# A routing stage with query weights and keys multiplied with each other first

## The chip, the cores and the metric

One core of a Trainium2 chip runs the whole program in one launch. The metric is the device time in microseconds (us), the median of several runs. The engines are named as in the profile: PE (TensorE, matrix products), PEld (its weight loads), DVE (VectorE), ACT (ScalarE), POOL (GpSimd) and SP (SyncE, which here only issues transfers). Results of PE land in PSUM, in banks of 512 float32 a partition; all other tiles lie in SBUF, 128 partitions wide.

## The reference, cut to what matters

The program is one layer of a decoder on 1,024 prompt tokens and 32 sample tokens, `D` = 1024. After the mixer comes PEER: each token picks 16 of 16,384 experts for each of 8 heads. The picks come from two halves of 128 keys each:

```python
q = (xt @ peer_wq).reshape(M, 8, 2, 128)              # xt: (M, 1024)
s = einsum('mhpd,hpnd->mhpn', q, peer_keys)           # two times 128 scores a head
s1, i1 = top_k(s[:, :, 0], 16); s2, i2 = top_k(s[:, :, 1], 16)
cand = s1[..., :, None] + s2[..., None, :]            # 16 x 16 sums, the best 16 of them
top, j = top_k(cand.reshape(M, 8, 256), 16)
idx = take_along_axis(cidx, j); wts = softmax(top)
```

Then the rows idx of two expert tables are used with the weights wts. All of it is float32.

## The kernel before, in words

The stages run one after the other: modulation, projection, GLA, RWKV, merge, and then the two stages of PEER. `peer_routes` is the first of these, `peer_experts` the second. A stage begins when the one before has ended on all engines.

A route is one head of one tile of 128 tokens. There are 9 tiles: four "dense" ones, four "unit" ones and one with the samples. For the dense tiles the stage does the whole routing and builds from the picks a matrix G of weights by expert; for the others it only stores the scores, and `peer_experts` picks from them. There are 32 dense, 32 unit and 8 sample routes, 72 in all, in the list `order`.

The loops of all engines run over slots r = 0 to 33. `slot(r)` holds dense route r, unit route r and, from r = 24 on, a sample route. PE and ACT call `routes(r + 1)` in slot r, so they are one slot ahead of DVE; `routes(0)` comes before the loop.

A route before the change:
- PE `query`: 2 halves x 8 matmuls (L2396), the weights `wq` against the turned tile `hT`, 128 columns each, into `q_b`.
- ACT `query`: copies the result to `qT` (L2281).
- PE `scores`: 2 matmuls (L2406), `qT` against `keys`, into the single bank `s_b`.
- ACT `scores`: copies them (L2275) to `sc` for DVE (dense) or to one of two halves of `sc_out`, which SP stores (L2230). A half is used again when its store has landed.

PE issues `query(c)` before `scores(c - 1)`, so that ACT copies q meanwhile. When a tile's first route comes up or shortly before, PE turns that tile (8 transposes, L2373) and ACT copies it to `hT_d`, `hT_g` or `hT_s` (L2257).

In slot r DVE interleaves two streams (`weave`): `keys` finds the best 16 in each half of dense route r, and `pairs` works on the sums of route r - 1 (L2084 to L2130). It then waits for ACT's exponentials (`exps`, L2136), which ACT issues only after all of `routes(r + 1)`, and writes the weights (L2141).

From slot 9 to 32 there are 4 batches of 4 tokens a slot, and 32 in slot 33. For a batch DVE writes one-hot rows into one of three buffers of `AB` (L2343), POOL multiplies half of them by the weights (L2359), PE multiplies the two halves (L2444) into one of two banks of `g_b`, and ACT copies the bank to `G` (L2317). DVE waits before batch b until PE has done batch b - 3. When 16 batches are done SP stores half a tile of G in four transfers (L2240). Every 8 slots, before a tile's first batch, PE transposes its picks (L2438) and ACT copies them (L2311); DVE's one-hots read the copy. PE does `routes(r + 1)` first and then the transposes and batches of slot r; ACT does `routes(r + 1)`, `exps(r)` and then its copies for the batches.

SP's queue holds, in order: h of the first tile, the identity, the first 256 columns of `wq`, `keys`, h of the second tile, the iota row, the rest of `wq`; then in every slot the next h tile where one is due, the stores of scores, and the stores of G.

Of the kernel before, what the change touches and what calls it, by code (L numbers as in the profile page):

```python
# [2152 lines left out]
def peer_routes(nc, t, hT_d):  # L2153


    with ExitStack() as ctx:
        s = Stage(nc, ctx, "route")
        ident, iota = s.sb("ident", [P, P]), s.sb("iota128", [P, KEYS])
        wq = s.sb("wq", [P, KD, 2 * HEADS * P])
# [3 lines left out]
        qT = s.sb("qT", [P, 2, 2 * P])  # L2163
# [6 lines left out]
        h_b, q_b = s.ps("h_b", [P, 2, 512]), s.ps("q_b", [P, 2, 512])  # L2170
        s_b, t_b, g_b = s.ps("s_b"), s.ps("t_b"), s.ps("g_b", [P, 2, 512])
        (consts_in, wq_in, wq_rest_in, turned, hT_ready, q_summed, q_ready, s_summed, s_ready, keys_done, best_ready,
         ex_ready, picked, p_turned, pT_ready, hot_ready, A_ready, g_summed, g_read, own) = (s.sem(n) for n in (
             "consts_in wq_in wq_rest_in turned hT_ready q_summed q_ready s_summed s_ready keys_done best_ready "
             "ex_ready picked p_turned pT_ready hot_ready A_ready g_summed g_read own").split())
        g_stored = [s.sem(f"g_stored{n}") for n in range(2)]
        h_in, sc_stored = [s.sem(f"h_in{n}") for n in range(2)], [s.sem(f"sc_stored{n}") for n in range(2)]
# [27 lines left out]
        with nc.Block() as block:  # L2205
            @block.sync
            def _(sp):
# [7 lines left out]
                first = 2 * P  # L2215
                sp.dma_start(wq[:, :, 0:first], t["peer_wq"][:, :, 0:first]).then_inc(wq_in, 16)
                sp.dma_start(keys[:, :, :], t["peer_keys"]).then_inc(wq_in, 16)
                load_h(1)
                sp.dma_start(iota[:, :], t["iota128"].broadcast_to([P, KEYS])).then_inc(consts_in, 16)
                sp.dma_start(wq[:, :, first:], t["peer_wq"][:, :, first:]).then_inc(wq_rest_in, 16)  # L2220
                loaded, stores = 2, 0
                for r in range(ROUTES + 2):
                    while loaded < len(turns) and turn_slot(loaded) <= r + 3:
                        load_h(loaded)
                        loaded += 1
                    for c in slot(r):
# [22 lines left out]
            def _(act):  # L2249
# [12 lines left out]
                def scores(c):  # L2262
# [12 lines left out]
                    act.copy(dst, s_b[:, 0:2 * KEYS]).then_inc(s_ready, 1)  # L2275

                def query(c):
                    act.wait_ge(q_summed, c + 1)
                    if c >= 2:
                        act.wait_ge(s_summed, c - 1)  # L2280
                    act.copy(qT[:, c % 2, :], q_b[:, c % 2, 0:2 * P]).then_inc(q_ready, 1)  # L2281

                def routes(r):
                    for c in slot(r):
                        kind, n = order[c]
                        if c == 0:
                            turn(0)
# [6 lines left out]
                        query(c)  # L2294
                        if c:
                            scores(c - 1)

                routes(0)
                for r in range(ROUTES + 2):
                    if r + 1 < ROUTES:  # L2300
                        routes(r + 1)
                    elif r + 1 == ROUTES:
                        scores(len(order) - 1)
# [60 lines left out]
            def _(pe):  # L2364
# [35 lines left out]
                def scores(c):  # L2400
                    h = order[c][1] % HEADS
                    pe.wait_ge(q_ready, c + 1)
                    if c:
                        pe.wait_ge(s_ready, c)
# [578 lines left out]
```

## Time and profile before

| | us |
|---|---|
| median of 3 runs | 4993.46 |
| lowest and highest run | 4990.34 and 4993.59 |
| span of the profiled execution | 4991.7 |
| PE busy in the span | 4350.6 (87%) |
| DVE busy in the span | 3329.5 (67%) |
| mean granted PE clock | 0.928 of full |

The profile was taken of one execution; its span goes from the first to the last instruction, and no time beside the span is given for it. The routing stage begins at about 2312 us of the span; its last stores are on their way until about 2921 us, when the expert stage starts. A timeline row gives the start and the duration, the engine and line, the written and read tiles, how many instructions were merged, and in brackets how long the engine was idle before it and what ended that.

### The profile page before, as it was taken

What the parts mean: (1) busy time and instruction counts of PE and PEld (TensorE: products, weight loads), DVE (VectorE), ACT (ScalarE), POOL (GpSimd) and SP (SyncE); (2) the same over time, 40 slices, a digit from 0 to 9 for tenths busy, and PEclk for the clock granted to TensorE, in tenths of its full rate; (3) what the DMA queues carried; (4) which work ended last, traced back from release to release, by engine and by line L of the source; (5) the groups of instructions that cost most, each with busy time, mean ns of one, the idle gap of its engine ahead of it and who ended that gap; (6) DMA issues with size and microseconds to landing.
All of it is one profiled execution on the core that took longest, in us unless ns stands there. A gap on an engine that the chain in (4) does not pass through costs nothing. (4 is left out here: it accounts for less than half of the span.)

```text
span 4991.7 us, 80525 instructions
## 1 busy us (share of the span) xinstructions
PE 4350.6 (87%) x30920; PEld 2981.7 (60%) x30920; DVE 3329.5 (67%) x6528; ACT 1122.5 (22%) x2257; POOL 1662.0 (33%) x1412
## 2 busy tenths in 40 slices
PE   6999998976888888996888679998999899989970
PEld 6999997755777876644888644443434344434430
DVE  4223332546566652123997759999999999999998
ACT  2000001435555452133333321101011110111101
POOL 0000000001112220000243456665666666666665
PEclk9999999668999999998999889999999999999985
DMA  5432224211211103213122289999999999999987
GB/s 201 167 111 94 91 93 141 92 61 39 90 31 31 29 28 132 80 59 141 34 77 84 75 302 380 355 400 336 399 348 405 329 398 359 381 350 382 376 335 293
DMA packets 350540, 1012.30 MB, mean 203 GB/s; under 512 B 39084, under 2 KB 122988, under 8 KB 344696
## 3 DMA queue, kind: packets, MB, share of 16 engines
q0 software_dynamic: 156672, 570.49, 29.4%
q1 hardware_dynamic: 193528, 437.24, 24.4%
q8 instruction: 217, 3.56, 0.3%
q14 instruction: 123, 1.01, 0.1%
HBM read 903.69 MB, written 103.92 MB: 202 GB/s over the span
## 5 line engine op out<-in xcount | busy, mean ns | idle before, releaser
L2817 PE MATMUL peer_v_b<-peer_vt,peer_mix 128*128 128x512 f32 x2048 | 942.9, 615 | 124.7 <-DVE peer_mix L2654 80.9
L2805 PE MATMUL peer_s_b<-dense_hT_d,peer_ut 128*128 128x512 f32 x2048 | 901.4, 593 | 25.0 <-DMA peer_ut<-in_peer_ut 25.0
L2589 POOL DMA_INDIRECT peer_ring<-in_peer_v,peer_idx x544 | 699.3, 1285 | 293.6 <-issue 160.7
L2817 PEld LDWEIGHTS peer_v_b<-peer_vt,peer_mix 128*128 128x128 f32 x2048 | 402.1, 198 | 649.6 <-issue 495.1
L2583 POOL DMA_INDIRECT peer_ring<-in_peer_u,peer_idx x544 | 595.0, 1094 | 475.4 <-DVE peer_acc L2706 245.6
L2805 PEld LDWEIGHTS peer_s_b<-dense_hT_d,peer_ut 128*128 128x128 f32 x2048 | 390.0, 191 | 515.7 <-issue 490.5
L1568 POOL TENSOR_TENSOR rw_An<-rw_abT,rwc_rw_join 128x256 f32<-128x256 f32 x160 | 134.4, 846 | 1620.7 <-DVE rw_abT L1481 1281.1
L2706 DVE SCALAR_TENSOR_TENSOR peer_acc<-peer_ring,peer_coef,peer_acc 128x1024 f32<-128x1024 f32 x534 | 653.5, 1278 | 0.0
L2745 DVE CUSTOM_DVE_ANT_0 peer_ring<-peer_ring,peer_h 128x1024 f32<-128x1024 f32 x544 | 637.7, 1218 | 2.0 <-DVE peer_h L2722 1.0
L57 PE MATMUL proj_acc<-proj_hT_high,proj_w_low 128*128 128x352 f32 x1584 | 513.9, 324 | 16.7 <-DVEq L403 16.7
L58 PE MATMUL proj_acc<-proj_hT_low,proj_w_high 128*128 128x352 f32 x1584 | 508.7, 321 | 0.0
L59 PE MATMUL proj_acc<-proj_hT_high,proj_w_high 128*128 128x352 f32 x1584 | 508.2, 321 | 0.0
L2359 POOL TENSOR_TENSOR route_AB<-route_AB,route_picksT 128x512 f32<-128x512 f32 x128 | 211.2, 1674 | 793.8 <-DVE route_AB L2343 793.8
L50 DVE TENSOR_SCALAR proj_masked<-front_w 128x1024 uint32<-128x1024 uint32 x66 | 45.8, 694 | 509.4 <-PE proj_acc L59 508.4
L57 PEld LDWEIGHTS proj_acc<-proj_hT_high,proj_w_low 128*128 128x128 f32 x1584 | 298.0, 188 | 30.9 <-issue 26.9
L58 PEld LDWEIGHTS proj_acc<-proj_hT_low,proj_w_high 128*128 128x128 f32 x1584 | 298.4, 188 | 0.0
L59 PEld LDWEIGHTS proj_acc<-proj_hT_high,proj_w_high 128*128 128x128 f32 x1584 | 297.7, 188 | 0.0
L2444 PE MATMUL route_g_b<-route_AB 128*128 128x128 f32 x1024 | 165.5, 320 | 95.8 <-POOL route_AB L2359 86.2
L2343 DVE TENSOR_TENSOR route_AB<-route_iota,route_picksT 128x1024 f32<-128x1024 f32 x128 | 195.5, 1564 | 64.6 <-PE route_g_b L2444 45.4
L2444 PEld LDWEIGHTS route_g_b<-route_AB 128*128 128x128 f32 x1024 | 147.0, 224 | 113.6 <-POOL route_AB L2359 104.0
L1515 DVE TENSOR_TENSOR rw_T<-rw_T,rw_t_b 128x256 f32<-128x256 f32 x256 | 105.6, 419 | 158.4 <-PE rw_t_b L1684 155.7
L2601 ACT ACTIVATE peer_gelu<-peer_s_b 128x512 f32<-128x512 f32 x128 | 74.8, 593 | 597.1 <-PE peer_s_b L2805 596.7
(431 smaller groups left out, 6692.9 us busy)
## 6 DMA issues: line engine op xcount, KB each, us to landing
peer_ut<-in_peer_ut SPq DMA_DIRECT2D x128, 512.0 KB, 8.1
peer_vt<-in_peer_v SPq DMA_DIRECT2D x128, 512.0 KB, 9.1
pT<-proj_o SPq DMA_DIRECT2D x66, 528.0 KB, 3.0
front_w<-in_w_in SPq DMA_DIRECT2D x66, 512.0 KB, 3.9
G<-route_G SPq DMA_DIRECT2D x32, 1024.0 KB, 9.3
peer_gt<-G SPq DMA_DIRECT2D x64, 512.0 KB, 7.0
ahead_room<-in_w_ada SPq DMA_DIRECT2D x16, 1024.0 KB, 6.2
peer_ring<-in_peer_u,peer_idx POOLq DMA_INDIRECT x544, 11.7
```

Of the source, the lines that this page charges most:

```text
L57: pe.matmul(out, w[1], x[0], start=start, stop=False)
L58: pe.matmul(out, w[0], x[1], start=False, stop=False)
L59: return pe.matmul(out, w[0], x[0], start=False, stop=stop)
L2343: dve.tensor_tensor(AB[:, b % 3, :, :, :], iota[:, :].unsqueeze(1).unsqueeze(1).broadcast_to([P, 2, BATCH, KEYS]), picksT[:, 0:2, cells].u ...
L2359: pool.tensor_tensor(AB[:, b % 3, 0, :, :], AB[:, b % 3, 0, :, :], picksT[:, 2, cells].unsqueeze(2).broadcast_to([P, BATCH, KEYS]), ALU.mu ...
L2444: last = pe.matmul(g_b[:, b % 2, c * KEYS:(c + 1) * KEYS], AB[:, b % 3, 1, c, :], AB[:, b % 3, 0, c, :], start=True, stop=True)
L2583: pool.indirect_dma_start(out=ring[:, k, :], out_offset=None, in_=t["peer_u"], in_offset=bass.IndirectOffsetOnAxis(ap=idx[U % 2][:, k:k + ...
L2589: pool.indirect_dma_start(out=ring[:, k, :], out_offset=None, in_=t["peer_v"], in_offset=bass.IndirectOffsetOnAxis(ap=idx[U % 2][:, k:k + ...
L2706: dve.scalar_tensor_tensor(out=to, in0=ring[:, k, :], scalar=coef[:, k:k + 1], in1=to, op0=ALU.mult, op1=ALU.add).then_inc(v_used, 1)
L2745: dve.tensor_tensor_reduce(ring[:, k, :], ring[:, k, :], h[:, tile % 2, :], 1.0, 0.0, ALU.mult, ALU.add, dots[:, k:k + 1]).then_inc(u_used, 1)
L2805: last = pe.matmul(s_b[:, n % 3, :], ut[:, n % UT, k, :], hT_d[:, k, :], start=(k == 0), stop=(k == KD - 1))
L2817: last = pe.matmul(v_b[:, m % 4, :], mix[:, part % 2, e, tokens], vt[:, part % 2, e, cols], start=(e == 0), stop=(e == PART - 1))
```

## The change

For each of the 16 sets (a head's half) the product of its query weights and its keys is formed once, `wk` = wq keys^T, a 1024 x 128 matrix in SBUF. PE does this in `folds(h)`: 2 sets x 8 matmuls of 128 columns into the two banks of `g_b`, and ACT copies each bank (4 blocks) to `wk`. `folds(0)` is the first thing of the stage, `folds(n + 1)` comes behind the scores of dense route n for n = 0 to 6. Between two groups PE waits for ACT's copy of the bank that it writes next.

A route's scores are then 8 matmuls of 256 columns, `hT` as weights against `wk` of both halves, summed in one bank of `s_b`, which has two now. `query` and `qT` are gone, on PE and on ACT, and `scores(c)` stands at the place of `query(c)`: a route's scores are copied within its own slot, for the last route of a slot too.

The weights arrive transposed by set (`wqT`, 512 KB a set) through a ring of 3, loaded by SP: sets 0 to 3 at the start, and two more in each slot's part from r = 0 on, before the stores of that slot. A load of set n waits until set n - 3 is folded.

```diff
--- before.py
+++ after.py
...
-        wq = s.sb("wq", [P, KD, 2 * HEADS * P])
+        SETS = 3
+        wqT = s.sb("wqT", [P, SETS, D])
+        wk = s.sb("wk", [P, KD, 2 * HEADS, KEYS])
...
-        qT = s.sb("qT", [P, 2, 2 * P])
...
-        h_b, q_b = s.ps("h_b", [P, 2, 512]), s.ps("q_b", [P, 2, 512])
-        s_b, t_b, g_b = s.ps("s_b"), s.ps("t_b"), s.ps("g_b", [P, 2, 512])
...
+        h_b, s_b, t_b, g_b = s.ps("h_b", [P, 2, 512]), s.ps("s_b", [P, 2, 512]), s.ps("t_b"), s.ps("g_b", [P, 2, 512])
...
+        wk_b = g_b
...
                 load_h(0)
                 sp.dma_start(ident[:, :], t["ident"]).then_inc(consts_in, 16)
-                first = 2 * P
-                sp.dma_start(wq[:, :, 0:first], t["peer_wq"][:, :, 0:first]).then_inc(wq_in, 16)
-                sp.dma_start(keys[:, :, :], t["peer_keys"]).then_inc(wq_in, 16)
+                def load_wqT(n):
+                    if n >= SETS:
+                        sp.wait_ge(wk_summed, 2 * (n - SETS + 1))
+                    sp.dma_start(wqT[:, n % SETS, :], t["peer_wqT"][n]).then_inc(wqT_in[n % SETS], 16)
+
+                load_wqT(0)
+                sp.dma_start(keys[:, :, :], t["peer_keys"]).then_inc(keys_in, 16)
+                load_wqT(1)
+                load_wqT(2)
                 load_h(1)
                 sp.dma_start(iota[:, :], t["iota128"].broadcast_to([P, KEYS])).then_inc(consts_in, 16)
-                sp.dma_start(wq[:, :, first:], t["peer_wq"][:, :, first:]).then_inc(wq_rest_in, 16)
+                load_wqT(3)
                 loaded, stores = 2, 0
                 for r in range(ROUTES + 2):
                     while loaded < len(turns) and turn_slot(loaded) <= r + 3:
                         load_h(loaded)
                         loaded += 1
+                    for n in range(2 * r + 4, min(2 * r + 6, 2 * HEADS)):
+                        load_wqT(n)
...
                         if j >= 2:
                             act.wait_ge(sc_stored[j % 2], 16 * (j // 2))
                         dst = sc_out[:, j % 2, :]
-                    act.copy(dst, s_b[:, 0:2 * KEYS]).then_inc(s_ready, 1)
-
-                def query(c):
-                    act.wait_ge(q_summed, c + 1)
-                    if c >= 2:
-                        act.wait_ge(s_summed, c - 1)
-                    act.copy(qT[:, c % 2, :], q_b[:, c % 2, 0:2 * P]).then_inc(q_ready, 1)
+                    act.copy(dst, s_b[:, c % 2, 0:2 * KEYS]).then_inc(s_ready, 1)
+
+                def folds(h):
+                    for n in (2 * h, 2 * h + 1):
+                        for half in range(2):
+                            act.wait_ge(wk_summed, 2 * n + half + 1)
+                            act.copy(wk[:, 4 * half:4 * half + 4, n, :],
+                                     wk_b[:, half, :].rearrange("p (k c) -> p k c", k=4)).then_inc(wk_ready, 1)
...
                         if c == 0:
+                            folds(0)
                             turn(0)
...
-                        query(c)
-                        if c:
-                            scores(c - 1)
+                        scores(c)
+                        if kind == "dense" and n + 1 < HEADS:
+                            folds(n + 1)
...
                         routes(r + 1)
-                    elif r + 1 == ROUTES:
-                        scores(len(order) - 1)
...
-                def query(c):
+                def folds(h):
+                    for n in (2 * h, 2 * h + 1):
+                        pe.wait_ge(wqT_in[n % SETS], 16 * (n // SETS + 1))
+                        if n == 0:
+                            pe.wait_ge(keys_in, 16)
+                        for half in range(2):
+                            if n:
+                                pe.wait_ge(wk_ready, 2 * n - 1 + half)
+                            for k in range(4 * half, 4 * half + 4):
+                                last = pe.matmul(wk_b[:, half, (k % 4) * KEYS:(k % 4 + 1) * KEYS],
+                                                 wqT[:, n % SETS, k * P:(k + 1) * P], keys[:, n, :], start=True, stop=True)
+                            last.then_inc(wk_summed, 1)
+
+                def scores(c):
                     kind, n = order[c]
                     h = n % HEADS
                     if kind == "dense":
@@ -2384,33 +2408,20 @@
                         tile, x = (DENSE + n // HEADS, hT_g) if kind == "unit" else (TILES, hT_s)
                     if h == 0:
                         pe.wait_ge(hT_ready, 2 * turned_at(tile))
-                    if c == 0:
-                        pe.wait_ge(wq_in, 32)
-                    elif kind == "dense" and n == 1:
-                        pe.wait_ge(wq_rest_in, 16)
+                    if kind == "dense" and n < HEADS:
+                        pe.wait_ge(wk_ready, 4 * (n + 1))
                     if c >= 2:
-                        pe.wait_ge(q_ready, c - 1)
-                    for n in range(2):
-                        c0 = (2 * h + n) * P
-                        for k in range(KD):
-                            last = pe.matmul(q_b[:, c % 2, n * P:(n + 1) * P], wq[:, k, c0:c0 + P], x[:, k, :],
-                                             start=(k == 0), stop=(k == KD - 1))
-                    last.then_inc(q_summed, 1)
-
-                def scores(c):
-                    h = order[c][1] % HEADS
-                    pe.wait_ge(q_ready, c + 1)
-                    if c:
-                        pe.wait_ge(s_ready, c)
-                    for n in range(2):
-                        last = pe.matmul(s_b[:, n * KEYS:(n + 1) * KEYS], qT[:, c % 2, n * P:(n + 1) * P],
-                                         keys[:, 2 * h + n, :], start=True, stop=True)
+                        pe.wait_ge(s_ready, c - 1)
+                    for k in range(KD):
+                        last = pe.matmul(s_b[:, c % 2, 0:2 * KEYS], x[:, k, :], wk[:, k, 2 * h:2 * h + 2, :],
+                                         start=(k == 0), stop=(k == KD - 1))
                     last.then_inc(s_summed, 1)
 
...
                         if c == 0:
+                            folds(0)
...
-                        query(c)
-                        if c:
-                            scores(c - 1)
+                        scores(c)
+                        if kind == "dense" and n + 1 < HEADS:
+                            folds(n + 1)
...
                         routes(r + 1)
-                    elif r + 1 == ROUTES:
-                        scores(len(order) - 1)
...
@@ -2440,6 +2449,8 @@
                         pe.wait_ge(A_ready, b + 1)
                         if b >= 2:
                             pe.wait_ge(g_read, b - 1)
+                        elif b == 0:
+                            pe.wait_ge(wk_ready, 4 * HEADS)
...
-    o["peer_wq"] = i["peer_wq"][0].reshape(KD, P, 2 * HEADS * P).transpose(1, 0, 2)
+    o["peer_wqT"] = i["peer_wq"][0].reshape(D, 2 * HEADS, P).transpose(1, 2, 0)
```

## Rows read from the trace of the kernel before

**Rows 1.** The page: its first line, and the loads of one expert tile.
```profile
span 4991.7 us, 80525 instructions
...
peer_ut<-in_peer_ut SPq DMA_DIRECT2D x128, 512.0 KB, 8.1
```

**Rows 2.** Windows: length; busy PE, PEld, DVE, ACT, POOL; PE clock; DMA share, GB/s.
```profile
2312.00:2330.00 18.00, 1.97 (x8) 1.57 (x8) 0.00 (x0) 0.20 (x1) 0.00 (x0) 0.50 0.87 320
...
2437.00:2500.00 63.00, 53.32 (x429) 51.09 (x429) 60.32 (x161) 25.57 (x43) 27.64 (x17) 0.96 0.18 52
```

**Rows 3.** Timeline of PE, two routes: start, duration, instruction, count.
```profile
2383.89 3.74 PE L2396 MATMUL route_q_b<-route_hT_g,route_wq 128*128 128x128 f32 x32
2387.46 0.61 PE L2406 MATMUL route_s_b<-route_keys,route_qT 128*128 128x128 f32 x4
2387.91 3.74 PE L2396 MATMUL route_q_b<-dense_hT_d,route_wq 128*128 128x128 f32 x32
```

**Rows 4.** Timeline of all engines: last scores before a slot's end, and slot ends.
```profile
2362.47 0.61 PE L2406 MATMUL route_s_b<-route_keys,route_qT 128*128 128x128 f32 x4
...
2364.09 0.23 DVE L2141 TENSOR_SCALAR route_picks<-route_ex,route_z 128x16 f32<-128x16 f32 x1
...
2372.15 0.23 DVE L2141 TENSOR_SCALAR route_picks<-route_ex,route_z 128x16 f32<-128x16 f32 x1
...
2423.69 0.23 DVE L2141 TENSOR_SCALAR route_picks<-route_ex,route_z 128x16 f32<-128x16 f32 x1
```

**Rows 5.** Timeline of PE and DVE, slots 12 and 13.
```profile
2481.80 1.16 PE L2444 MATMUL route_g_b<-route_AB 128*128 128x128 f32 x8 [1.17 <-POOL route_AB L2359]
...
2483.07 1.74 DVE L2343 TENSOR_TENSOR route_AB<-route_iota,route_picksT 128x1024 f32<-128x1024 f32 x1 [0.24 <-PE route_g_b L2444]
...
2498.39 1.74 DVE L2343 TENSOR_TENSOR route_AB<-route_iota,route_picksT 128x1024 f32<-128x1024 f32 x1 [0.24 <-PE route_g_b L2444]
```

**Rows 6.** Timeline of DVE, slots 26 and 27, fourth one-hots.
```profile
2726.52 1.23 DVE L2343 TENSOR_TENSOR route_AB<-route_iota,route_picksT 128x1024 f32<-128x1024 f32 x1 [2.29 <-PE route_g_b L2444]
...
2743.14 1.23 DVE L2343 TENSOR_TENSOR route_AB<-route_iota,route_picksT 128x1024 f32<-128x1024 f32 x1 [2.28 <-PE route_g_b L2444]
```

**Rows 7.** Timeline of SP and ACT in slot 25.
```profile
2685.99 9.80 SPq L2240 DMA_DIRECT2D G<-route_G  x4
...
2702.68 0.37 ACT L2275 COPY route_sc_out<-route_s_b 128x256 f32<-128x256 f32 x1 [5.78 <-DMA sc<-route_sc_out]
```

**Rows 8.** Timeline of PE: wider records in the merge and the expert stage.
```profile
2146.67 14.36 PE L1831 MATMUL mg_acc<-mg_rw,mga_w 128*128 128x352 f32 x48
...
3012.70 7.03 PE L2805 MATMUL peer_s_b<-dense_hT_d,peer_ut 128*128 128x512 f32 x16
```

**Rows 9.** Timeline of PE: start of the stage, one turned tile.
```profile
2327.74 1.97 PE L2373 MATMUL route_h_b<-route_ident,route_hb 128*128 128x128 f32 x8 [35.40 <-DMA route_iota<-in_iota]
...
2336.58 1.04 PE L2373 MATMUL route_h_b<-route_ident,route_hb 128*128 128x128 f32 x8
...
2338.78 3.84 PE L2396 MATMUL route_q_b<-route_hT_g,route_wq 128*128 128x128 f32 x32 [1.16 <-ACT route_hT_g L2257]
```

**Rows 10.** Timeline of DVE: waits in slots 15, 17, 23 and 30.
```profile
2529.91 1.88 DVE L2343 TENSOR_TENSOR route_AB<-route_iota,route_picksT 128x1024 f32<-128x1024 f32 x1 [1.10 <-PE route_g_b L2444]
...
2559.20 4.34 DVE L2343 TENSOR_TENSOR route_AB<-route_iota,route_picksT 128x1024 f32<-128x1024 f32 x3 [3.19 <-ACT route_picksT L2311]
...
2664.70 1.23 DVE L2343 TENSOR_TENSOR route_AB<-route_iota,route_picksT 128x1024 f32<-128x1024 f32 x1 [7.84 <-PE route_g_b L2444]
...
2800.94 1.22 DVE L2343 TENSOR_TENSOR route_AB<-route_iota,route_picksT 128x1024 f32<-128x1024 f32 x1 [6.64 <-PE route_g_b L2444]
```

**Rows 11.** Timeline of PE in slot 17, and of DVE in slots 9 and 10.
```profile
2562.51 6.41 PE L2444 MATMUL route_g_b<-route_AB 128*128 128x128 f32 x32 [4.15 <-POOL route_AB L2359]
...
2431.76 4.34 DVE L2343 TENSOR_TENSOR route_AB<-route_iota,route_picksT 128x1024 f32<-128x1024 f32 x3
...
2447.84 4.34 DVE L2343 TENSOR_TENSOR route_AB<-route_iota,route_picksT 128x1024 f32<-128x1024 f32 x3
```

More of the change, by code:

```diff
@@ L2169, in peer_routes @@
         r_ = Router(s, iota)
-        h_b, q_b = s.ps("h_b", [P, 2, 512]), s.ps("q_b", [P, 2, 512])
-        s_b, t_b, g_b = s.ps("s_b"), s.ps("t_b"), s.ps("g_b", [P, 2, 512])
-        (consts_in, wq_in, wq_rest_in, turned, hT_ready, q_summed, q_ready, s_summed, s_ready, keys_done, best_ready,
+        h_b, s_b, t_b, g_b = s.ps("h_b", [P, 2, 512]), s.ps("s_b", [P, 2, 512]), s.ps("t_b"), s.ps("g_b", [P, 2, 512])
+        wk_b = g_b
+        (consts_in, keys_in, turned, hT_ready, wk_summed, wk_ready, s_summed, s_ready, keys_done, best_ready,
          ex_ready, picked, p_turned, pT_ready, hot_ready, A_ready, g_summed, g_read, own) = (s.sem(n) for n in (
-             "consts_in wq_in wq_rest_in turned hT_ready q_summed q_ready s_summed s_ready keys_done best_ready "
+             "consts_in keys_in turned hT_ready wk_summed wk_ready s_summed s_ready keys_done best_ready "
              "ex_ready picked p_turned pT_ready hot_ready A_ready g_summed g_read own").split())
         g_stored = [s.sem(f"g_stored{n}") for n in range(2)]
+        wqT_in = [s.sem(f"wqT_in{n}") for n in range(SETS)]
         h_in, sc_stored = [s.sem(f"h_in{n}") for n in range(2)], [s.sem(f"sc_stored{n}") for n in range(2)]
```

## The prediction

> **What bounds the kernel now.** I read the page first: the span is 4991.7 us [rows 1]. The routing stage lies at about 2312 to 2914 us. The table of windows shows TensorE (PE) at 53.3 and VectorE (DVE) at 60.3 of 63 us in one stretch of it [rows 2]: both are busy, so an average does not say which sets the pace. I went on to the waits of single instructions in the timeline, slot by slot. A slot r is one turn of the loops: DVE picks the best keys of dense route r and pairs those of route r-1, PE works on the routes of slot r+1, and from slot 9 on four batches of G follow. I call a slot's end the DVE instruction at L2141; there are 32.
>
> Three parts with different limits come out.
>
> Slots 1 to 8 (to 2423.69): PE and DVE are level. One route costs PE 4.02 us from one start to the next (32 records of queries, 3.57 us, and 4 of scores, 0.45 us), two routes 8.04 us [rows 3]; two slot ends lie 8.06 us apart [rows 4]. PE has nothing to spare here.
>
> Slots 9 to 22: a slot takes 15.32 us (2483.07 to 2498.39, the fourth one-hot of two slots). That one-hot waits only 0.24 us for PE, while PE itself sat idle 1.17 us before the first batch, for POOL [rows 5]. The ring AB goes DVE, POOL, PE, DVE: PE's route work is hidden.
>
> Slots 23 to 30: a slot has a third route (samples). The fourth one-hots are 16.62 us apart and wait 2.29 us [rows 6]: PE is the bound. Two of these slots (25 and 29, where SP has stored G) are different: ScalarE (ACT) stands 5.78 us for a store of scores that is queued on SP and DMA behind four stores of G, whose issue alone takes 9.80 us [rows 7], and the one-hots wait behind ACT.
>
> After slot 30 no routes are left, and the 32 last batches run on their own.
>
> **The cost of the new work, step by step.** The page counts two matmul records for one float32 matmul. A record of 128 columns takes 3.57/32 = 0.1116 us; the row says 3.74, so a row's time holds 0.17 beyond its last start [rows 3]. For 256 columns there is no row. The nearest are 352 columns, (14.36 - 0.17)/48 = 0.2956 us, and 512 columns, (7.03 - 0.17)/16 = 0.4288 us [rows 8]. On the line through 128 and 352 lies 0.2167, on that through 352 and 512 lies 0.2157. I take 0.2165. The ends are 0.1116 (no dearer than the narrow one) and 0.2956 (as the 352); since three widths lie on one line within 1%, I let them into the range only as a rival. A route then costs 8 matmuls = 16 x 0.2165 = 3.46 us in place of 4.02: 0.56 less, and ACT's copy of q (0.37 us, off the path) goes.
>
> The Trainium skill's page "TensorE: Matmul & The Clock Gate", section "Back-to-back issue gap", gives 81 ns a matmul at 128 columns and 131 ns at 512 for streams of weight loads and matmuls. By that rule a 256-column record would be about 1.2 times a 128-column one, an estimate of 0.134 us and 2.1 us a route, and the time would come near the last rival below. The trace disagrees: 512 against 128 is 3.8 times [rows 3, 8].
>
> Folding a head is 2 sets x 8 matmuls = 32 records = 3.57 us on PE, 8 heads 28.6 us. Over the stage PE does 72 x 0.56 = 40.3 us less and 28.6 more: 11.7 us less. But they fall in different places.
>
> **Slots 0 to 8.** Start: PE begins when the constants are in, the last of them iota, queued behind 3 MB (h, a first slice of wq, keys, h); it starts at 2327.7 [rows 9]. Now 3.6 MB are ahead (wqT sets 0 to 2, keys, two h tiles). The bounds are 0 and 3 us; at 320 GB/s in that stretch [rows 2] 0.5 MB is 1.5 us, and larger pieces help; I take 1.0: 2328.7. The first head's 32 records meet the low clock, 0.50 in that stretch [rows 2]: between 3.6 us (full) and 7.1 (half); I take 7.1: 2335.8. Turning a tile and copying it costs PE 2338.78 - 2336.58 = 2.2 [rows 9]: 2338.0. Scores 0: 2341.5. Then folds 1, turn, unit 0, dense 1: 3.57 + 2.2 + 3.46 + 3.46 = 2354.2. Folds 2, unit 1, dense 2, folds 3, unit 2: 3.57 + 3.46 + 3.46 + 3.57 + 3.46 = 2371.7. The chain from the end of the slot's last scores (2362.92) over ACT's exps to L2141 is 1.17 us [rows 4]: slot 1 ends at 2372.9 instead of 2364.09.
>
> ACT issues all of slot r+1's score and fold copies before exps(r), so DVE's slot r cannot end before PE has finished slot r+1's routes and the folds among them. From slot 2 to slot 5 (routes 3 to 6, folds 4 to 7) the period is therefore 3.57 + 6.92 = 10.49 us instead of 8.06: 2383.4; 2394.8 (with 0.9 of a turn); 2405.3; 2415.8. Slots 6 to 8 have no folds: DVE's 8.06 again, 2423.9, 2432.0, 2440.0. Before, slot 8 ended at 2423.69 [rows 4]; the turn in slot 7 that had held DVE is now hidden by PE's lead. Loss: 16.3 us.
>
> What hides the rest. ACT's four fold copies a head run beside PE. Turning a tile is 8 records and two such copies: of its 2.20 us [rows 9] the records take 0.89, so 1.31 is left for two copies and the hand-overs, about 0.55 a copy and 0.2 for hand-overs. A fold bank is needed again two groups, 1.79 us, after its own group starts; group, hand-overs and copy make 0.89 + 0.2 + 0.55 = 1.64 to 1.7. If this cover fails, each of 4 groups a slot adds the difference. The wqT loads wait on SP for the fold of set n-3; the set is needed 10.5 or 17 us later, and a load of 512 KB lands in 8.1 us [rows 1]. SP's own store of unit r stands behind the load that waits for folds r+1, but those come before unit r on PE, so nothing is held; load_h stands behind the same and is needed four slots later. Were a set late, PE, ACT's copies behind it and exps all slip by that amount.
>
> **Slots 9 to 22.** PE's 1.12 us less a slot only lengthens its idle time: nothing. Exceptions: slot 15, where a turn had made PE late and the one-hot waited 1.10 us instead of 0.24, 0.9; slot 17, where the transposes of picks stand behind PE's routes and DVE waited 3.19 us, 1.1 [rows 10]. Gain 2.0.
>
> **Slots 23 to 30.** Three routes are 1.68 us less. Slot 23 (wait 7.84): 1.7. Slots 24, 26, 27, 28: from 16.62 to the floor of 15.32, 1.3 each, 5.2. Slot 30 (wait 6.64): 1.7 [rows 10]. Slots 25 and 29 are set by the stores: nothing, and now the sample's scores too are copied before exps and need the store behind the one that ended the wait: a 128 KB store and a copy, about 0.6 us lost each. Sum: gain 7.4.
>
> After slot 31 all is as before; the expert stage starts that much later.
>
> **The clock.** In slots 9 to 22 PE's idle time before the first batch grows from 1.2 to 2.3 us. After 4.15 us of it the clock stood at half: the 32 records of four batches took 6.41 us, 0.2 each [rows 11]. After 1.17 it had not fallen: 8 records in 1.16, tail included [rows 5]. Slot 9, whose batches ran at half clock, took 2447.84 - 2431.76 = 16.08 us [rows 11], 0.76 more than 15.32. Bounds: 0 and 14 x 0.76 = 10.6. 2.3 is nearer to 1.2 than to 4.15, so I take two slots, 1.5 us.
>
> **Sum**: +16.3 - 2.0 - 7.4 + 1.5 = +8.4 us, a span of 5000.1. The median of the runs is 1.8 above the span (4993.46 against 4991.7), the profile gives no other time of its own: 5002.
>
> **Rivals.**
> *The clock falls in every slot 9 to 22.* For it: the idle time doubles, and POOL also makes PE pause between batches. Against it: at 1.17 us of idle time these slots run at full clock. It decides once it falls in more than four slots. Price 10.6 in place of 1.5: 5011. The Trainium skill (same page, section "HAM oscillation — how this bites in real kernels") says that PE pausing between bursts is throttled again at each pause, which is this rival; the trace agrees at 4.15 us and not at 1.17.
> *A fold stalls.* The bank's turnaround is within 0.1 us of PE's pace, or wqT lands late in the crowded start; 1 us a head on 5 slots: 5007.
> *PE's relief is felt in slots 9 to 22 too.* 14 x 1.12 = 15.7 less: 4986. Against it stands PE's idle time in front of each batch.
> *The other side: 256 columns cost as 128.* A route is 1.79 us, a slot with folds 7.1, below DVE's 8.06. Slot 8 then ends about 4.4 us earlier than before, slots 15 to 30 give 20 us (23 and 30 up to 6.5 each): 4969. Against it the line through three widths.
>
> **How the numbers follow.** Forecast 0.57, clock 0.2, stall 0.1, relief 0.09, cheap columns 0.04. The forecast's own spread is 4996 to 5008 (start 0 to 3 us, clock, 0.3 us a slot of folds). 0.2% is 10 us, about what runs of this kernel can tell apart. Below 4983.5: 0.04. Above 5003.5: clock and stall 0.27 (where they come at all they mostly pass it), and a third of the forecast's spread, 0.17: 0.44. The range 4991 to 5012 takes in clock and stall and leaves out relief and cheap columns and a little above.
>
> **What would show it.** Right: records of 256 columns 0.216 us apart; slot ends 10.5 us apart from slot 2 to 5; first slot end near 2373; fourth one-hots 15.3 apart in 9 to 22 with PE idle 2.3; 15.3 in 26 to 28; ACT still waiting for stores in 25 and 29. Wrong: slots with folds near 8 us, waits for wqT or for the fold copies, one-hots 16.1 apart with half clock, or a change outside the stage.

## The result and the profile after

The change made the kernel slower by 0.14%: the median of 20 runs is 5001.14 us against 4993.87 us of 20 runs of the kernel before, ratio 1.0014, 95% interval 1.0008 to 1.0021. The forecast was 5002.

The spans of the two profiled executions, 4993.3 us after and 4991.7 us before, differ by less than that, and the first thing to read is why. The table of windows over most of GLA, a stage that the change does not touch, gives (columns as in [rows 2]) for the kernel before and then after:

```profile
875.00:1155.00 280.00, 224.50 (x946) 164.04 (x944) 135.92 (x227) 110.02 (x165) 0.00 (x0) 0.65 0.22 77
```

```profile
875.00:1150.00 275.00, 211.34 (x949) 155.46 (x948) 139.01 (x232) 114.55 (x172) 0.00 (x0) 0.70 0.22 79
```

The granted clock was 0.65 in one execution and 0.70 in the other. From a transfer early in GLA (L661, at 867.74 us before and 868.61 after) to one early in RWKV (L1227, at 1164.85 and 1155.45) it took 297.1 us before and 286.8 after; RWKV, which is not changed either, gave 4 us of that back. The merge's last store was issued at 2306.99 us before and at 2301.61 after:

```profile
2306.99 1.36 SPq L1874 DMA_DIRECT2D h<-mga_gla  x3
```

So from here on I take times from that instruction on, the *entry*. The stage's end is the first transfer of the expert stage (2921.31 and 2922.79 us). From entry to end it took 614.3 us before and 621.2 after: +6.9 us, which agrees with the +7.3 of the medians. From the stage's end to the end of the span both took the same (2070.4 and 2070.5 us). The slot ends (the DVE instruction at L2141), in us after the entry, with the time since the slot end before in brackets:

| slot | before | after | difference |
|---|---|---|---|
| 1 | 57.1 | 63.1 | +6.0 |
| 2 | 65.2 (8.1) | 73.7 (10.6) | +8.6 |
| 5 | 90.2 (8.1) | 106.4 (10.6) | +16.2 |
| 8 | 116.7 (8.2) | 131.0 (8.2) | +14.3 |
| 22 | 336.5 (15.3) | 349.6 (15.3) | +13.1 |
| 24 | 375.7 (16.6) | 385.0 (15.1) | +9.3 |
| 25 | 404.3 (28.6) | 415.0 (30.0) | +10.7 |
| 28 | 454.1 (16.6) | 462.5 (16.3) | +8.4 |
| 30 | 495.3 (20.2) | 501.4 (17.6) | +6.1 |
| 32 | 526.4 (15.1) | 532.6 (15.1) | +6.1 |

**The slots with folds.** PE in the timeline after; these rows answer to [rows 3]:

```profile
2356.43 3.84 PE L2397 MATMUL route_g_b<-route_keys,route_wqT 128*128 128x128 f32 x32
2360.11 3.62 PE L2416 MATMUL route_s_b<-route_wk,route_hT_g 128*128 128x256 f32 x16
2363.57 3.62 PE L2416 MATMUL route_s_b<-route_wk,dense_hT_d 128*128 128x256 f32 x16
```

A fold (of one head, L2397) and two routes fill PE without a gap: 32 records of folds in 3.68 us (2356.43 to 2360.11), a route in 3.46 us (2360.11 to 2363.57), where it had been 4.02. A record of 256 columns takes 3.46/16 = 0.216 us. The ends of slots 1, 2, 3 and 8 on DVE, against [rows 4]:

```profile
2364.74 0.23 DVE L2141 TENSOR_SCALAR route_picks<-route_ex,route_z 128x16 f32<-128x16 f32 x1
...
2375.34 0.23 DVE L2141 TENSOR_SCALAR route_picks<-route_ex,route_z 128x16 f32<-128x16 f32 x1
...
2386.80 0.23 DVE L2141 TENSOR_SCALAR route_picks<-route_ex,route_z 128x16 f32<-128x16 f32 x1
...
2432.61 0.23 DVE L2141 TENSOR_SCALAR route_picks<-route_ex,route_z 128x16 f32<-128x16 f32 x1
```

It takes 10.60 us from slot 1 to 2, the sum of a fold and two routes (3.68 + 2 x 3.46). The start, against [rows 9], with iota's issue and the first fold:

```profile
2301.61 1.36 SPq L1874 DMA_DIRECT2D h<-mga_gla  x3
...
2311.00 0.70 SPq L2228 DMA_DIRECT2D route_iota<-in_iota  x1
...
2320.95 6.41 PE L2397 MATMUL route_g_b<-route_keys,route_wqT 128*128 128x128 f32 x32 [33.99 <-DMA route_iota<-in_iota]
...
2327.20 1.04 PE L2384 MATMUL route_h_b<-route_ident,route_hb 128*128 128x128 f32 x8
```

PE starts 19.3 us after the entry (20.8 before), although 0.5 MB more is queued ahead.

**The slots with a third route.** Fourth one-hots of slots 26 and 27, against [rows 6]:

```profile
2730.87 1.70 DVE L2354 TENSOR_TENSOR route_AB<-route_iota,route_picksT 128x1024 f32<-128x1024 f32 x1 [1.28 <-PE route_g_b L2455]
...
2746.26 1.40 DVE L2354 TENSOR_TENSOR route_AB<-route_iota,route_picksT 128x1024 f32<-128x1024 f32 x1 [0.58 <-PE route_g_b L2455]
```

15.39 us apart instead of 16.62, with waits for PE of 1.28 and 0.58 instead of 2.29 and 2.28. SP and ACT in slot 25, against [rows 7]:

```profile
2690.68 11.36 SPq L2251 DMA_DIRECT2D G<-route_G  x4
...
2707.69 0.72 ACT L2286 COPY route_sc_out<-route_s_b 128x256 f32<-128x256 f32 x2 [14.26 <-DMA sc<-route_sc_out]
...
2708.61 0.47 ACT L2322 COPY route_picksT<-route_t_b 128x384 f32<-128x384 f32 x1
```

ACT's wait for the stores behind G is 14.26 us instead of 5.78: it now waits there from 2693.43 on, with nothing else to do. The slot ends when the stores do, as before, and SP's issue of the four stores of G in front of them took 11.36 us instead of 9.80. Two score copies follow at once (0.72 us), where there was one.

### The profile page after: what moved, and what is told of

Its sections match the earlier page's. It is cut to its first block and busy times, and to the rows that moved or that the text cites. A ratio compares the mean times of both kernels' runs of the same rounds, so it can differ in the third digit from the quotient of the medians.

```text
span 4993.3 us, 78012 instructions
## 1 busy us (share of the span) xinstructions
PE 4336.1 (87%) x29736; PEld 2936.4 (59%) x29736; DVE 3329.3 (67%) x6528; ACT 1115.8 (22%) x2217; POOL 1677.3 (34%) x1412
## 5 line engine op out<-in xcount | busy, mean ns | idle before, releaser
L2600 POOL DMA_INDIRECT peer_ring<-in_peer_v,peer_idx x544 | 709.7, 1305 | 293.1 <-issue 160.7
## 6 DMA issues: line engine op xcount, KB each, us to landing
peer_ring<-in_peer_u,peer_idx POOLq DMA_INDIRECT x544, 11.7
```

The costliest lines, as they stand in the source:

```text
L2600: pool.indirect_dma_start(out=ring[:, k, :], out_offset=None, in_=t["peer_v"], in_offset=bass.IndirectOffsetOnAxis(ap=idx[U % 2][:, k:k + ...
```

## The experiments

All ratios are to the kernel before, run on the same chip (medians there 4992.87, 4992.12 and 4992.61 us in the three sets). Slot ends and the stage's length, both after the entry, are from the one profile of each run.

**1. Without the folds.** `folds(0)` and `folds(n + 1)` are out of PE's and ACT's `routes`. The product with the keys is left out, so the scores are not the true ones; their number and size are. SP loads `wk` directly:

```diff
-                load_wqT(0)
+                sp.dma_start(wk[:, :, 0:2, :], t["peer_wq"][:, :, 0:2, :]).then_inc(keys_in, 16)
...
-                load_wqT(3)
+                sp.dma_start(wk[:, :, 2:, :], t["peer_wq"][:, :, 2:, :]).then_inc(wqT_in[0], 16)
```

> The changed kernel without its folds: wk is loaded from the query weights as they are, so the product with the keys is left out and the scores are h times the query weights. Transfers at the start as in the kernel before. Theory A (the loss is PE's time for the folds in slots 0 to 5, the return is the third route in slots 23 to 30): slots 2 to 5 go back to about 8.06 us, slot 8 ends about 14 us earlier against the stage's start than in the changed kernel, slots 9 to 30 stay as they are, and the time is about 4986 us, ratio to before 0.998. Theory B (the 256-column scores or their place in the queues are the loss): slots 2 to 5 stay above 9 us and the time is at 4997 or more.

Measured: 4980.09 us, ratio 0.9977 (0.9965 to 0.9989). Slots 2 to 5 take 8.06 to 8.15 us, slot 8 ends at 109.0, 22.0 us earlier than after the change, more than the 14 expected: 11.1 of it already in slot 1, whose path holds four folds. Slots 9 to 30 take 371.1 us together, 370.4 after the change, and none differs by more than 1.3. The stage is 20.7 us shorter than after the change. Theory A holds; the folds cost 22 us, and without them the new form is 7.7 us ahead of the kernel before at slot 8 (109.0 against 116.7).

**2. Every fold twice.**

```diff
-                            for k in range(4 * half, 4 * half + 4):
+                            for k in 2 * list(range(4 * half, 4 * half + 4)):
```

> The changed kernel with every fold matmul issued twice; the results are the same. If PE sets the pace of slots 0 to 5, slots 2 to 5 go from 10.6 to 14.2 us, and slot 8 ends 28 us later, time about 5029, ratio to before 1.007. If the pace there were set by ACT's copies, the loads of wqT or the order of queues, most of it is hidden: less than 10 us.

Measured: 5028.15 us, ratio 1.0068 (1.0053 to 1.0082). PE in one slot:

```profile
2384.78 3.62 PE L2416 MATMUL route_s_b<-route_wk,dense_hT_d 128*128 128x256 f32 x16
2388.23 7.31 PE L2397 MATMUL route_g_b<-route_keys,route_wqT 128*128 128x128 f32 x64
2395.37 3.62 PE L2416 MATMUL route_s_b<-route_wk,route_hT_g 128*128 128x256 f32 x16
```

The fold takes 7.14 us, still with no gap before the next route, and slots 2, 4 and 5 take 14.1. Slot 8 ends at 158.4, 27.4 us later than after the change, and the stage is 27.0 us longer. The time of the folds passes to the end, and it is PE's.

**3. Exponentials ahead of the folds.** In ACT's `routes`, and for the other slots as before:

```diff
+                        if kind == "dense" and 1 < n < HEADS - 1:
+                            act.wait_ge(best_ready, n - 1)
+                            r_.exps(act).then_inc(ex_ready, 1)
                         if kind == "dense" and n + 1 < HEADS:
                             folds(n + 1)
```

> The changed kernel, with ACT's exponentials of slots 1 to 5 issued right behind the dense scores' copy, ahead of the folds and the unit scores. Theory A1 (DVE's slot end is held by ACT's order, 6.9 us behind the scores it needs, and the spacing by PE): slot ends 2 to 5 still 10.6 us apart but 6 us earlier, and slots 6 to 8 keep the 6 us: about 4995 us, ratio to before 1.000. Theory A2 (only PE's throughput counts, the order costs nothing): within 1.5 us of the changed kernel, 5000 or more.

Measured: 4996.19 us, ratio 1.0012 (1.0001 to 1.0023), which does not separate from the changed kernel's 1.0014. In the profile slots 1 to 5 do end 7 us earlier (56.0, 99.3), 10.6 us apart, but slot 6 takes 14.04 us:

```profile
2403.45 0.23 DVE L2141 TENSOR_SCALAR route_picks<-route_ex,route_z 128x16 f32<-128x16 f32 x1
...
2417.29 0.16 DVE L2140 RECIPROCAL route_z<-route_z 128x1 f32<-128x1 f32 x1 [5.68 <-ACT route_ex L2136]
2417.49 0.23 DVE L2141 TENSOR_SCALAR route_picks<-route_ex,route_z 128x16 f32<-128x16 f32 x1
```

DVE waits 5.68 us for the exponentials of slot 6, which ACT issues behind the whole of routes 7. Slot 8 ends at 130.7 (131.0 after), and the stage is 624.5 us long, 3.3 more than after the change, which the medians do not bear out: slots 18, 21 and 23 took 0.8, 1.0 and 1.8 us more, with PE at half clock in their batches or in those just before. Theory A1 was right on the order and wrong on what it is worth.

**4. The same for slots 1 to 8** (`1 < n < HEADS + 2`).

> As exps_early, but the exponentials of slots 1 to 8 are all issued behind the next dense scores. If exps_early gave its 7 us back only because slot 6 still waited for the whole of its routes, slot 8 now ends about 6 us earlier than in the changed kernel (125 instead of 131 us after the stage's entry) and the time is about 4995. If PE's total is the limit there, slot 8 ends within 1.5 us of 131.

Measured: 4999.25 us, ratio 1.0013 (1.0005 to 1.0022). Slot 8 ends at 125.4, as the first theory said, yet the time did not follow. Slot 9 takes 17.8 us instead of 15.4, since the transposes of picks now wait for PE's routes: 2.4 of the 5.6 us. Slots 21 and 23 take 16.7 and 22.1 us instead of 15.7 and 20.3. They do the same in exps_early and in the changed kernel with four buffers (run 5), which leave slot 9 as it was, so this is not the new order's doing but the clock's. PE in slot 22:

```profile
2652.28 1.16 PE L2458 MATMUL route_g_b<-route_AB 128*128 128x128 f32 x8 [2.85 <-POOL route_AB L2373]
2654.26 5.76 PE L2458 MATMUL route_g_b<-route_AB 128*128 128x128 f32 x24 [0.82 <-POOL route_AB L2373]
```

The granted clock was 0.50 over the second row, and 24 records took 5.76 us. The stage is 620.9 us long, 0.3 less than after the change. Whether the order is worth the 3 us that are left stays open: the intervals of the two ratios are that wide.

**5. Four buffers for outgoing scores**, in the changed kernel and in the kernel before:

```diff
-                        if j >= 2:
-                            act.wait_ge(sc_stored[j % 2], 16 * (j // 2))
-                        dst = sc_out[:, j % 2, :]
+                        if j >= 4:
+                            act.wait_ge(sc_stored[j % 4], 16 * (j // 4))
+                        dst = sc_out[:, j % 4, :]
```

> The changed kernel with 4 buffers for outgoing scores instead of 2. Theory A (in slots 25 and 29 ACT stands 14 us for the stores behind G, and exponentials and picks wait behind it): slot 25 goes from 30.0 to about 18.5 us, slot 29 from 21.3 and slot 30 from 17.6 to about 15.5, together 18 us less: about 4983 us, ratio to before 0.998. Theory C (the stall is covered and another wait takes its place): less than 5 us gained.

> The kernel before with 4 buffers for outgoing scores. Theory A: slots 25, 29 and 30 fall to PE's pace of 16.6 us (25: about 20.5 with its transposes), together 16 us less: about 4978 us, ratio 0.997; the change itself, changed kernel with 4 buffers against this one, then costs about 5 us. If the change's return depended on the stores, the two would differ by 14 us instead.

Measured: 4982.64 us, ratio 0.9988 (0.9973 to 1.0002), and 4977.17 us, ratio 0.9972 (0.9960 to 0.9983). Slot 25 takes 21.0 and 22.9 us, slot 29 takes 15.1 and 16.6. The one-hots of slot 25 in the changed kernel with 4 buffers wait 5.60 us for the picks, not 13.7:

```profile
2704.99 4.34 DVE L2354 TENSOR_TENSOR route_AB<-route_iota,route_picksT 128x1024 f32<-128x1024 f32 x3 [5.60 <-ACT route_picksT L2322]
```

The stages are 608.8 and 602.4 us long: the change costs 6.4 us with free stores as it does (6.9) with blocked ones. What the change returns from slot 22 to slot 32 is 7.2 us with free stores and 6.9 with blocked ones, so it does not hang on the stores; but these cost both kernels 12 us. Both gained less than expected (18 and 16). In the changed kernel 3.4 of that are slots 18, 21 and 23 at half clock, as in exps_early, and they are in the 6.4 too. The intervals of the two ratios overlap, so the times alone do not separate the two.

**6. PE kept busy in front of the batches**, 8 matmuls into a bank of their own before a slot's first batch (slots 9 to 22).

```diff
+                        if b % (BATCHES // HEADS) == 0 and r + 1 < ROUTES - HEADS:
+                            for _ in range(8):
+                                pe.matmul(fill_b[:, 0:KEYS], ident[:, :], keys[:, 0, :], start=True, stop=True)
                         pe.wait_ge(A_ready, b + 1)
```

> The changed kernel with 8 extra matmuls of 128 columns (1.8 us, into a bank that nobody reads) in front of the first batch of each slot from 9 to 22, where PE is idle 2.3 us. If the slots of 16.1 us among them (slot 10 in the changed kernel) come from the clock falling in that idle time, they go to 15.3 and none is above 15.7 but those with a transpose of picks. If they have another cause, they stay.

Measured, in one execution only: 5000.05 us. The filler leaves 0.68 us of idle time, and slot 10 takes 15.08 instead of 16.08:

```profile
2462.17 1.95 PE L2452 MATMUL route_fill_b<-route_keys,route_ident 128*128 128x128 f32 x16
2464.80 1.16 PE L2459 MATMUL route_g_b<-route_AB 128*128 128x128 f32 x8 [0.68 <-POOL route_AB L2371]
```

But slots 15 and 19 take 16.3 and 16.5 (15.3 and 15.5 after the change), so "none above 15.7" failed. In slot 15 the clock was full (1.00 from 2529 to 2546), but a turn had made PE late and the filler stood in front of the batches:

```profile
2541.28 1.95 PE L2452 MATMUL route_fill_b<-route_keys,route_ident 128*128 128x128 f32 x16
2543.07 1.95 PE L2459 MATMUL route_g_b<-route_AB 128*128 128x128 f32 x16
```

The stage is 621.0 us long. With the filler slot 10 was fast; but over slots 9 to 22 the granted clock was 0.97 instead of 0.91, and they took 218.6 us in both kernels. Without the folds (run 1) it was 0.88 and they took 218.9.

**7. The unit and sample routes moved to where PE has time**, two ways, both with 4 buffers. `late` deals them as below; the ten lists of one route at the end stand for one route each in front of every third of the last batches:

```diff
+        rest = [("unit", n) for n in range(ROUTES - HEADS, ROUTES)] + [("sample", n) for n in range(HEADS)]
         for r in range(ROUTES):
...
+            slots.append([("dense", r)] + ([("unit", r - HEADS)] if r >= HEADS else []))
+        slots += [rest[0:3], rest[3:6]]
+        slots += [[x] for x in rest[6:]]
```

and `spread` as:

```diff
+        rest = [("unit", n) for n in range(ROUTES)] + [("sample", n) for n in range(HEADS)]
+        for r in range(ROUTES + 2):
+            count = 0 if r < HEADS else 1 + (r % 2 or r >= ROUTES)
+            slots.append(([("dense", r)] if r < ROUTES else []) + rest[:count])
+            rest = rest[count:]
```

> The changed kernel with its unit and sample routes moved to where PE has time: unit route n in slot n + 8, the last 8 unit routes and the 8 sample routes after slot 31 (three in each of slots 32 and 33's parts, the rest one in front of every third of the last 32 batches), and 4 buffers for outgoing scores. If PE's time in slots 0 to 8 and in slots 23 to 30 is what the change loses and returns, a slot with a fold costs PE 7.1 us, below DVE's 8.06: slot 1 ends about 50 us after the stage's entry (57.1 before), slot 8 at about 107 (116.7 before), slots 23 to 30 run at 15.3, and the stage is 30 to 40 us shorter than before: about 4958 us, ratio 0.993. If the folds cost by something else (their copies on ACT, their loads), slots 2 to 5 stay above 9 us and the ratio above 0.995.

> As late, but the 40 unit and sample routes are dealt out over slots 8 to 33, one in even slots and two in odd ones, two in slots 32 and 33, none among the last batches; 4 buffers for outgoing scores. If late lost 17 us in its last batches because PE's routes stood in front of the batches, that is gone: slot 8 still ends near 109 us after the entry, slots with a third route take 15.1 to 16.3, the stage ends near 578 (592.8 in late, 614.3 before): about 4957 us, ratio 0.993. If not, it stays above 588.

> The kernel before (queries, then scores) with the same dealing out and 4 buffers. Without folds in the way its slot 8 ends at about 108 us as well, but slots with a third route take 16.6 us (12 of them, 1.3 us each): the stage ends near 594, about 4973 us, ratio 0.996. So with PE's slack in slots 0 to 8 the folding would be worth about 15 us. If a third route costs the same in both, they are equal and folding is worth nothing.

| | time, us | ratio (interval) | slot 1 | slot 8 | slot 22 | slot 32 | stage |
|---|---|---|---|---|---|---|---|
| before | | | 57.1 | 116.7 | 336.5 | 526.4 | 614.3 |
| after | 5001.14 | 1.0014 (1.0008 to 1.0021) | 63.1 | 131.0 | 349.6 | 532.6 | 621.2 |
| before, 4 buffers | 4977.17 | 0.9972 (0.9960 to 0.9983) | 56.5 | 116.1 | 336.0 | 512.9 | 602.4 |
| late | 4972.03 | 0.9950 (0.9938 to 0.9962) | 52.0 | 109.0 | 327.8 | 488.3 | 592.8 |
| spread | 4969.70 | 0.9949 (0.9936 to 0.9962) | 52.5 | 109.5 | 339.0 | 500.3 | 590.4 |
| spread, with queries as before | 4993.65 | 0.9999 (0.9991 to 1.0008) | 57.3 | 115.4 | 354.5 | 520.5 | 610.7 |

In late the slots with folds take 8.06 us: the folds are covered by DVE, and slot 8 ends 22 us earlier than after the change, as early as without any fold. Up to slot 32 late is 38 us ahead of before, but its last batches take 104.5 us instead of 87.9. There every third batch has a route of PE in front of it, and DVE's one-hots wait for PE:

```profile
2837.68 4.34 DVE L2371 TENSOR_TENSOR route_AB<-route_iota,route_picksT 128x1024 f32<-128x1024 f32 x3 [2.38 <-PE route_g_b L2474]
...
2841.73 1.67 PE L2433 MATMUL route_s_b<-route_wk,route_hT_s 128*128 128x256 f32 x7
...
2843.24 1.95 PE L2474 MATMUL route_g_b<-route_AB 128*128 128x128 f32 x16
...
2844.41 4.34 DVE L2371 TENSOR_TENSOR route_AB<-route_iota,route_picksT 128x1024 f32<-128x1024 f32 x3 [2.39 <-PE route_g_b L2474]
```

spread has none of that, and its last part takes 90.1 us, but its third routes cost more than the forecast 15.1 to 16.3: where a turn or transposes of picks come with them, or a slow clock, the slot takes 17 to 20 us, as slot 12 (20.0, with a turn and after slow batches; 19.7 at full clock in spread with queries as before):

```profile
2466.54 5.77 PE L2468 MATMUL route_g_b<-route_AB 128*128 128x128 f32 x24 [0.82 <-POOL route_AB L2383]
2472.09 4.04 PE L2429 MATMUL route_s_b<-route_wk,dense_hT_d 128*128 128x256 f32 x16
2475.97 3.62 PE L2429 MATMUL route_s_b<-route_wk,route_hT_g 128*128 128x256 f32 x16
2479.42 1.04 PE L2397 MATMUL route_h_b<-route_ident,route_hb 128*128 128x128 f32 x8
2481.62 3.72 PE L2429 MATMUL route_s_b<-route_wk,route_hT_g 128*128 128x256 f32 x16 [1.16 <-ACT route_hT_g L2281]
```

So the times are 14 us (late) and 13 us (spread) above the expected ones, and the same within their intervals. Both are below the two kernels of this study. The kernel before with 4 buffers has a longer stage too (602.4 us), but the intervals of the ratios touch (0.9960 is in all three). The last two rows of the table, spread with folds and with queries, price the folding where there is room for it: 590.4 against 610.7 us, 20 us for the folded form (I had expected 15), and 24 by the medians. The lead is 5.9 us at slot 8, 15.5 at slot 22 and 20.2 at slot 32, so most of it arises in slots 9 to 32, where the third routes are.

## Why the prediction was right

By its own steps:

- *The price of 256 columns*, on the line between 128 and 512: forecast 0.2165 us, measured 0.216. The Trainium skill's "TensorE: Matmul & The Clock Gate" (section "Back-to-back issue gap"), from which the prediction had worked out an estimate of 0.134 us, does not hold for these float32 records. This was the term with the widest ends, and it decided between 5002 and 4969. The mechanism that the prediction named, folds that cost their full time where PE and DVE are level and a return only where a third route makes PE the bound, is what the runs show.
- *Slots 0 to 8*: forecast +16.3, measured +14.3 at slot 8. The period was 10.60 for 10.49 (a fold takes 3.68, not 3.57; with twice the matmuls it took 7.14, which is 64 x 0.1116, so the 0.11 is most likely a wait for the banks that longer groups cover). The start was mis-sized the other way: PE began 1.4 us earlier than before and not 1.0 later, and the first fold took 6.3 us and not 7.1. The start lies outside the forecast's bounds of 0 and 3 us. The kernel before also has a wait that the prediction's rows do not show: PE stood 2.04 us for the rest of `wq` before its second dense route (2345.11). The new loads have no such wait. That it is PE's time and not the order of ACT's queue or a load is shown by fold_twice and no_fold.
- *What hides the rest*: it held. The fold copies (0.59 us each) cost PE 0.11 us a head at most, and there is no wait of PE for a load of wqT after the start.
- *ACT's order*: the prediction said that a slot's end is held by exps behind the folds. It is, by 7 us in slots 1 to 5. With exps_early all of it came back in slots 6 and 7, where DVE waited for exponentials behind PE's routes. With exps_all 2.4 of 5.6 us came back in slot 9, and the times show no gain that is clear of noise.
- *Slots 9 to 22*: forecast -2.0 and +1.5 for the clock; measured -1.3 together. Slot 15 gave 1.0 and slot 17 1.4; slot 10 lost 1.0 to the clock and slot 11 gave 0.3 back. PE's idle time in front of a slot's first batch was the forecast 2.3 us only in slots 12, 14 and 16; in the others it was between nothing and 6.65. PE in slots 10 and 12, against [rows 11] and [rows 5], and windows over a part of the batches of slot 12 and over slots 9 to 22:

```profile
2459.95 7.00 PE L2455 MATMUL route_g_b<-route_AB 128*128 128x128 f32 x32 [2.64 <-POOL route_AB L2370]
...
2491.36 1.16 PE L2455 MATMUL route_g_b<-route_AB 128*128 128x128 f32 x8 [2.31 <-POOL route_AB L2370]
...
2493.60:2497.00 3.40, 3.27 (x16) 2.97 (x16) 3.19 (x9) 1.05 (x1) 2.66 (x2) 0.50 0.00 0
...
2432.61:2651.21 218.60, 173.34 (x898) 151.63 (x896) 204.17 (x561) 72.75 (x117) 93.08 (x55) 0.91 0.26 76
```

  The kernel before, a part of the batches of slot 13 and slots 9 to 22:

```profile
2499.00:2502.40 3.40, 3.29 (x14) 3.10 (x15) 3.19 (x8) 1.40 (x2) 3.03 (x3) 0.51 1.01 284
...
2423.69:2643.50 219.81, 183.28 (x1457) 175.19 (x1456) 204.69 (x560) 83.15 (x145) 92.10 (x55) 0.94 0.26 76
```

  So the rival of a falling clock came true in its condition (more than four slots: in the changed kernel the clock stood at half in a part of the batches of slots 9, 10, 12, 14, 16, 17, 19 and 21, in the kernel before of six slots) and not in its price. The prediction charged 0.76 us for each such slot; slots 12, 14 and 16 took 15.32 or 15.33 us all the same, and only slot 10, slow in all its 32 records, lost time. The reading behind the term was wrong too: after 1.17 us of idle time the clock stayed full in slot 12 of the kernel before, but it was 0.51 a little later in slot 13, at no cost. That one slow slot at 1.0 us took the place of two at 0.76 is luck.

  The Trainium skill's "TensorE: Matmul & The Clock Gate" (section "HAM oscillation — how this bites in real kernels") describes a kernel with pauses of 3 to 5 us, each followed by throttled matmuls. The 4.15 us pause of slot 17 agrees; the pauses of 1.2 to 2.7 us, against which the prediction had held it too, are shorter and no test of it.
- *Slots 23 to 30*: forecast -7.4, measured -6.9. Slots 24 and 27 gave 1.5 each, but 26 and 28 only 0.5 and 0.3: neighbouring slots alternate between 15.1 and 16.3 us, also at full clock, 15.7 on average instead of the floor of 15.3. What makes them alternate I have not tested. Slot 25 lost 1.4 and slot 29 0.3, not 0.6 each; slot 23 gave 2.2 and slot 30 2.6, not 1.7 each.
- *The sum*: +8.4 forecast, +6.9 in the stage and +7.3 in the medians. Measured in parts it is +14.3, -1.3, -6.9 and +0.7, the last behind slot 32, where the forecast had nothing. Each part is within 2 us. That the total is within 1 us of the medians is partly luck: with four buffers, which play no part before slot 25, the changed kernel took 3.4 us more for slots 9 to 23, in slots at half clock.

The chances of same and slower had been nearly level, and 7.3 us lies a little under the 10 us of the bound; 20 runs a side resolve it all the same, with an interval that lies wholly above 1.

## What to carry to other kernels

A change that takes work from an engine overall (here 11.7 us of PE by the forecast's sum; PE's busy time in the stage fell from 470.4 to 465.8 us) can still lose, when the new one-time work falls where that engine sets the pace and the saving where it waits for others. Ask of each saved and each added microsecond which slot it is in. The remedy here was to move other work, not to shorten it: the routes that nobody was waiting for were PE's load in just the slots where the folds had to be done, and dealing them out, with 4 buffers on both sides, turned the folded form from 5.5 us behind the old one in its own order (medians 4982.6 against 4977.2; stages 6.4 apart) to 7.5 ahead of it (4969.7; stages 12.0 apart); the old form under the same dealing lost 16 (4993.7). These medians are from different sets, and for the first two of the three steps the intervals of the ratios overlap or touch; the stages say the same. And a store queue whose few buffers sit behind large transfers (12 us here) is worth a look before either.

## What the runs showed of the hardware

PE's granted clock stood at half in parts of many slots of the routing stage, and it cost time only where it covered the wrong part. Idle times of 2.3 us were followed, 2.2 to 2.4 us behind the first batch's start, by a clock of 0.50 (slots 12, 14 and 16 of the changed kernel, 15.3 us each); after 2.64 us (slot 10) all 32 records were slow and the slot lost 1.0 us; slow batches before slot 23 cost 1.8 us in three other variants (exps_early, exps_all and four buffers). Over slots 9 to 22 the granted clock was 0.88, 0.91 and 0.97 in three kernels that took 218.9, 218.6 and 218.6 us.

In GLA the mean granted clock was 0.65 in one execution and 0.70 in the other, and the entry of the routing stage moved by 5.4 us with no change ahead of it; over the twelve profiles it lies between 2295.3 and 2311.7 us. A comparison of two spans (1.6 us apart) would have hidden three quarters of the change.

With a first load of 3.6 MB, mostly in rows of 4 KB and more, PE started 9.95 us after iota's issue (2311.00 to 2320.95); in the kernel before, with 3 MB, a part of it in rows of 1 KB, it was 11.7 us. Over all runs it is 8.9 to 10.2 us with the new loads and 10.5 to 12.6 with the old ones; the length of the rows was not tested by itself.
